# Gate units of the first layer as seven half-size products, and modulation tiles moved to the second layer's projections

## The chip, the cores and the metric

The kernel runs on one core of a Trainium2 chip. TensorE (PE) multiplies, VectorE (DVE) and ScalarE (ACT) work on what it leaves in PSUM, GpSimd (POOL) and SyncE (SP) here only issue DMAs. The metric is the device time of one execution in microseconds, as the median of several runs.

## The reference

Two blocks follow each other, for 256 tokens of width 1024 in float32. The first has two transformer layers over 256 latent and 256 context tokens; in the second layer only the latent tokens are still needed.

```python
def trunk_layer(h_lat, h_ctx, c, c_ctx, w_mod, b_mod, ...):
    m_lat = (jax.nn.silu(c) @ w_mod + b_mod)[:, None, :]
    m_ctx = jax.nn.silu(c_ctx) @ w_mod + b_mod
    sh1, sc1, g1, sh2, sc2, g2 = jnp.split(m_lat, N_MOD, -1)
    ...
    u_lat = h_lat * (1.0 + sc1) + sh1
    y_lat, y_ctx = token_mixers(u_lat, u_ctx, w_in, ...)
    h_lat = layer_norm(DN_ALPHA * h_lat + g1 * y_lat, ln1_g, ln1_b)
    u_lat = h_lat * (1.0 + sc2) + sh2
    h_lat = layer_norm(DN_ALPHA * h_lat + g2 * expert_choice_ffn(u_lat, ...), ln2_g, ln2_b)
    ...

def merge_branches(branches, gate_logits, w_branch, w_out):
    gates = jax.nn.sigmoid(gate_logits)
    merged = gates[..., :D_MODEL] * (branches[0] @ w_branch[0])
    for i in range(1, N_BRANCH):
        merged = merged + gates[..., i * D_MODEL:(i + 1) * D_MODEL] * (branches[i] @ w_branch[i])
    return merged @ w_out
```

The gate logits are 4096 columns of `u @ w_in`. `c` and `c_ctx` are the conditions; six vectors of 1024 per layer come from them by the modulation weights `w_mod`.

## The kernel before

Activations lie with features on partitions: `h` and `u` are 128 x 8 x 512, eight tiles of 128 features, the latent tokens in columns 0 to 255 and the context tokens in 256 to 511 (T = 512 in layer 1, T = 256 in layer 2). All weights of TensorE come as **units** of 1 MB (128 x 8 x 256: 1024 inputs, 256 outputs) through `ring`, eight slots; SP fetches unit n+8 when TensorE has used unit n (`units_used`). A few units of the expert stages are **parked** elsewhere in SBUF by POOL's queue (`park`).

A layer goes: projections (`prepare`: queries, keys, values and the Fourier branch, unit by unit), then `mix_branches`, then the output projection with its normalization, then the experts.

`mix_branches` runs 16 **chunks**. In chunk c TensorE multiplies gate unit c with `u` (L1047, two halves j of 128 outputs, into the banks `gb` and `gb + 1`), and then a quarter of a branch's weights with the branch (L1068, into `wb` and `wb + 1`). Between them lie the steps of attention: `attend(i)` turns the probabilities of pair i (L990), mixes the values of pair i-1 (L1003) and makes the scores of pair i+1 (L977). Layer 1 has 24 pairs, so two in each of the chunks 0 to 11 and none after. ScalarE takes exponents (L1757), copies turned probabilities (L1771) and takes the tanh of each half of the gate out of PSUM into `gate` (L1799). VectorE makes the softmax (L2447 to L2462), copies mixed values (`keep`, L2471) and merges: (tanh + 1) times the branch product, into `merged` (L2482 for the first four chunks, L2487 and L2488 after).

The **modulation** vectors not yet known are made on VectorE beside all this: 80 tiles of 128 features. One tile is 512 KB of turned weights; `tensor_tensor_reduce` multiplies it with the conditions, spread over all partitions, and sums (L2322 for `c_ctx`, L2325 for `c`). The first 48 tiles need both, the last 32 (second layer, from the first gate vector on) only `c`. POOL fetches them into three slots, and after the last values are mixed into nine. `MOD_PREPARE` tells how many are made at which place of layer 1's projections, `MOD_MIX` how many in each chunk of layer 1: 1, then 3 in each of ten, then 3, 10, 10, 9, 0.

Engines follow the order in which their code is written; semaphores tie them together. Layer 2's chunks 1 to 15 already make a gate unit as **seven products** (`seven_products`): the weights are split into 2 x 2 blocks, the tokens too, and seven products of sums of blocks replace eight.

## Time and profile before

| | us |
|---|---|
| median of 3 runs | 2863.21 (2862.33 to 2864.49) |
| the profiled execution | 2864.46, its span 2862.6 |
| TensorE busy | 2722.6 (95%) |
| VectorE busy | 1350.7 (47%) |
| ScalarE busy | 436.0 (15%) |
| TensorE's granted clock, mean | 0.998 of full speed |

The page's slices are 71.6 us each. A float32 matmul is recorded as two instructions; their modelled ends overlap the next start a little. Timelines count from the start of the span. "[1.96 <-DMA ...]" behind a row is how long the engine sat idle before it, and what ended that.

Stages of the first layer: projections until 141 us, chunks 142 to 488, output projection and normalization to 590, experts and their normalization to 1084; the second layer's projections are 1084 to 1163, and its chunks follow.

### The profile page before, as it was taken

Reading aid. Unit: us, or ns where it says so; the run is one execution under the profiler, and the core shown is the slowest. Engines: PE = TensorE matmul, PEld = TensorE weight load, DVE = VectorE, ACT = ScalarE, POOL = GpSimd, SP = SyncE. Lnnn points to the kernel's source line nnn. Section 1 sums busy time; section 2 is a strip of 40 time slices with the busy share of each in tenths; the row PEclk is TensorE's granted clock in tenths of the full one; section 3 lists DMA queues with packets and bytes.
Section 4 is the critical chain, followed back from the end, with each engine's and each line's share of the span. In section 5 each row is a group of like instructions: output and inputs, shape, how many; then the busy total and the mean of one; then the engine's idle time right before and its main releaser. Section 6 shows DMA issues by size and latency. Waiting matters only on the chain.

```text
span 2862.6 us, 42389 instructions
## 1 busy us (share of the span) xinstructions
PE 2722.6 (95%) x17586; PEld 1977.2 (69%) x17586; DVE 1350.7 (47%) x2753; ACT 436.0 (15%) x873; POOL 75.4 (3%) x137
## 2 busy tenths in 40 slices
PE   7999999998899899999988998899999999999998
PEld 3544444576666567788644444488788998988997
DVE  3856656442222233785411111179734764843763
ACT  0222220210000012231100000011422211122110
POOL 0100002000000000000100000000000000000000
PEclk9999999999999999999999999999999999999999
DMA  9623339379999985233899999954232444333441
GB/s 377 202 103 122 122 128 356 121 317 421 420 407 421 421 348 165 100 115 148 331 421 421 420 384 421 421 203 160 100 134 104 175 163 147 135 140 116 162 162 45
DMA packets 114765, 685.48 MB, mean 239 GB/s; under 512 B 20752, under 2 KB 22032, under 8 KB 39712
## 3 DMA queue, kind: packets, MB, share of 16 engines
q1 hardware_dynamic: 84144, 600.79, 53.1%
q0 software_dynamic: 16992, 69.54, 6.7%
q10 hardware_dynamic: 13456, 12.59, 1.7%
q8 instruction: 139, 2.28, 0.3%
q14 instruction: 34, 0.28, 0.0%
HBM read 679.46 MB, written 3.41 MB: 239 GB/s over the span
## 4 chain that ended last, share of the span: by engine, by line
PE 37%; DMA 14%; DVE 1%; issue 0%; ACT 0%; SPq 0%; DVEq 0%; ACTq 0%
PE ps L780 14%; DMA ring<-units 14%; PE ps L752 11%; PE ps L1527 2%; PE ps L1346 2%; PE ps L1222 2%; PE ps L1488 1%; DMA early_values<-arena 1%; PE ps L1358 0%; PE ps L1378 0%; PE ps L1088 0%; PE ps L815 0%; PE ps L789 0%; PE ps L798 0%; PE ps L1276 0%
## 5 line engine op out<-in xcount | busy, mean ns | idle before, releaser
L1222 PE MATMUL ps<-ring,arena 128*32 128x256 f32 x2928 | 359.8, 382 | 45.9 <-DMA ring<-units 44.4
L1207 PE MATMUL ps<-ring,arena 128*64 128x256 f32 x2960 | 339.3, 381 | 45.3 <-DMA ring<-units 45.1
L1207 PEld LDWEIGHTS ps<-ring,arena 128*64 128x64 f32 x2960 | 227.0, 137 | 148.7 <-issue 65.5
L1222 PEld LDWEIGHTS ps<-ring,arena 128*32 128x32 f32 x2928 | 175.2, 109 | 222.5 <-DMA ring<-units 90.9
L752 PE MATMUL ps<-h,ring 128*128 128x256 f32 (+1 forms) x992 | 246.0, 408 | 3.2 <-ACT h L1706 2.1
L1047 PE MATMUL ps<-u,ring 128*128 128x512 f32 (+1 forms) x544 | 235.1, 586 | 0.5 <-DVE arena L2345 0.5
L752 PEld LDWEIGHTS ps<-h,ring 128*128 128x128 f32 x992 | 186.7, 190 | 61.3 <-issue 34.7
L1047 PEld LDWEIGHTS ps<-u,ring 128*128 128x128 f32 x544 | 102.6, 191 | 126.7 <-issue 125.1
L2681 DVE COPY u<-ps 32x512 f32<-32x512 f32 (+1 forms) x128 | 70.9, 554 | 209.9 <-PE ps L1222 116.9
L752 PE MATMUL ps<-arena,ring 128*128 128x256 f32 x640 | 139.5, 379 | 1.3 <-DVE arena L3115 1.3
L752 PEld LDWEIGHTS ps<-arena,ring 128*128 128x128 f32 x640 | 121.4, 190 | 18.1 <-DVE arena L3008 1.7
L2669 DVE SCALAR_TENSOR_TENSOR arena<-arena,ps 128x256 f32<-128x256 f32 x48 | 20.2, 421 | 233.3 <-ACT arena L1896 233.0
L2673 DVE TENSOR_TENSOR arena<-arena,ps 128x256 f32<-128x256 f32 x48 | 20.2, 421 | 228.8 <-PE ps L1207 124.4
L1896 ACT ACTIVATE arena<-ps 128x256 f32<-128x256 f32 x48 | 18.4, 383 | 550.7 <-PE ps L1222 298.5
L2868 DVE SCALAR_TENSOR_TENSOR arena<-arena,vec 128x256 f32<-128x256 f32 x240 | 97.1, 477 | 0.0
L1068 PE MATMUL ps<-arena 128*128 128x512 f32 (+1 forms) x256 | 90.2, 495 | 1.4 <-DVE arena L2471 1.4
L780 PE MATMUL ps<-arena 128*128 128x128 f32 x768 | 89.7, 275 | 0.0
L780 PEld LDWEIGHTS ps<-arena 128*128 128x128 f32 x768 | 87.7, 192 | 0.0
L780 PE MATMUL ps<-con,arena 128*128 128x128 f32 x720 | 85.3, 274 | 0.0
L2220 DVE TENSOR_TENSOR arena<-ring 128x512 f32<-128x512 f32 x61 | 42.0, 689 | 91.0 <-PE ps L780 91.0
L780 PEld LDWEIGHTS ps<-con,arena 128*128 128x128 f32 x720 | 82.8, 192 | 0.0
L1068 PEld LDWEIGHTS ps<-arena 128*128 128x128 f32 x256 | 46.4, 190 | 43.1 <-issue 40.6
(501 smaller groups left out, 3958.3 us busy)
## 6 DMA issues: line engine op xcount, KB each, us to landing
ring<-units SPq DMA_DIRECT2D x568, 1024.0 KB, 13.4
slots<-turned_mod POOLq DMA_DIRECT2D x62, 512.0 KB, 5.2
arena<-turned_mod POOLq DMA_DIRECT2D x18, 512.0 KB, 11.2
arena<-quarters ACTq DMA_DIRECT2D x32, 256.0 KB, 2.9
arena<-units POOLq DMA_DIRECT2D x7, 1024.0 KB, 7.2
h<-tokens SPq DMA_DIRECT2D x4, 512.0 KB, 12.2
arena<-neighbours ACTq DMA_DIRECT2D x32, 64.0 KB, 8.8
arena<-tokens ACTq DMA_DIRECT2D x1, 2048.0 KB, 14.2
```

The source lines that it names most:

```text
L752: last = nc.tensor.matmul(ps[:, g + j, 0:n], w[:, kt, j * P:(j + 1) * P], rhs[:, q * KT + kt, 0:n], start=(q == 0 and kt == 0), stop=(q == ...
L780: last = nc.tensor.matmul(ps[:, bank, place * P:(place + 1) * P], lhsT[:, k // 2, k % 2, :], rhs[:, k // 2, k % 2, :], start=(q == 0 and k ...
L1047: last = nc.tensor.matmul(ps[:, gb + j, 0:T], w[:, kt, j * P:(j + 1) * P], u[:, kt, 0:T], start=(kt == 0), stop=(kt == KT - 1))
L1068: last = nc.tensor.matmul(ps[:, wb + j, 0:T], quarter[done % 2][:, kt, j * P:(j + 1) * P], branch[:, 2 * br + kt, 0:T], start=(kt == 0), s ...
L1207: last = nc.tensor.matmul(ps[j * slots:(j + 1) * slots, bank, lo:lo + UC], lhsT[:, kt, 0:slots], row_of(w[j], kt), start=(kt == 0), stop=( ...
L1222: last = nc.tensor.matmul(ps[j % 4 * slots:(j % 4 + 1) * slots, banks[j // 4], 0:UC], lhsT[:, kt, 0:slots], row_of(w[j], kt), start=(kt == ...
L1346: last = nc.tensor.matmul(ps[:, g + j, 0:S], w[:, kt, j * P:(j + 1) * P], h[:, kt, 0:S], start=(kt == 0), stop=(kt == KT - 1))
L1488: last = nc.tensor.matmul(ps[:, base + p % 2, 0:S], w[:, kt, p % 2 * P:(p % 2 + 1) * P], mem[:, kt, :], start=(kt == 0), stop=(kt == KT - 1))
L1527: last = nc.tensor.matmul(ps[:, outs[c], j * S:(j + 1) * S], w[:, kt, j * P:(j + 1) * P], mixin[:, q * KT + kt, :], start=(q == 1 and kt = ...
L2220: v.tensor_tensor(two(to[0]), two(w[:, 0:4, P:UC]), two(w[:, 4:8, P:UC]), ALU.add).then_inc(dve_step, 1)
L2681: last = v.tensor_copy(y4[half][CAP * e4:CAP * (e4 + 1), st, :] .rearrange("p (a j n) -> p a j n", j=beside, n=UC)[:, :, j, :], src.rearra ...
L2868: ins = v.scalar_tensor_tensor(conv[:, t, :], src, k, conv[:, t, :], ALU.mult, ALU.add)
```

## The change

**Gate units of layer 1.** Chunks 1 to 15 make their unit with seven products of four matmuls each, 128 x 128 weights by 256 columns: the tokens are cut at column 256 (latent and context), the weights at input 512 and at output 128. VectorE makes four sums of weight blocks for the next unit in each chunk (`first_wide_sums`, `last_wide_sums`) and, once, four sums of token blocks; they lie in ring slots 4 to 7, so units 16 to 34 pass through the four slots 0 to 3 (`slot_of`). The products land in `gb`, `gb + 1`, `wb` and `wb + 1`. ScalarE copies the first out; VectorE adds the rest up (`early_blocks`, `add_fifth`, `late_blocks`) into `gate`; ScalarE then takes the tanh of all 1024 columns in place. The branch product waits for `gates_added`, since it needs the banks `wb`.

TensorE, chunk 1, the first row of each run of matmuls. Before (gates, turn, mix, scores, the second half of the gates, the branch product):

```order
L1047 MATMUL ps<-u,ring 128x512 [waits gate_kept,unit_loaded_0]
...
L1003 MATMUL ps<-arena 64x128 [waits turned_kept]
...
L977 MATMUL ps<-arena 128x512 [waits rotated,exps_ready]
...
L1047 MATMUL ps<-u,ring 128x512 [waits gate_kept]
...
L977 MATMUL ps<-arena 128x256 [waits rotated,exps_ready]
...
L1068 MATMUL ps<-arena 128x512 [waits merged_step,quarter_loaded_1]
```

And now, with the seven products on L1056 (turning is L1020, mixing L1033, scores L1007, the branch product L1124):

```order
L1056 MATMUL ps<-u,ring 128x256 [waits gate_kept,unit_loaded_0]
L1056 MATMUL ps<-u,ring 128x256 x7
L1056 MATMUL ps<-ring 128x256 [waits wide_weight_blocks_summed,wide_token_blocks_summed]
...
L1020 MATMUL ps<-con,arena 128x128 [waits turned_kept,probs_ready]
...
L1007 MATMUL ps<-arena 128x512 [waits rotated,exps_ready]
...
L1056 MATMUL ps<-ring 128x256 [waits merged_step]
...
L1056 MATMUL ps<-ring 128x256 [waits wide_fifth_products_added]
...
L1020 MATMUL ps<-con,arena 128x128 [waits turned_kept,probs_ready]
...
L1124 MATMUL ps<-arena 128x512 [waits gate_blocks_added,quarter_loaded_1]
...
L1056 MATMUL ps<-u,ring 128x256 [waits gate_kept,unit_loaded_1]
```

Three products stand ahead of the first attention step and four behind it, 28 matmuls. Of these four the first waits for the merge that the branch product waited for, the last for VectorE's addition of the product before; and the branch product waits for VectorE's last addition.

VectorE, chunk 1. Before (the end of a softmax, merge, a tile for both conditions, the copy of mixed values, a softmax, two tiles):

```order
L2460 RECIPROCAL small<-small 128x2 [waits exps_ready]
L2462 TENSOR_TENSOR arena<-arena,small 128x1024 [waits dve_step]
L2482 SCALAR_TENSOR_TENSOR h<-arena,ps 128x1024 [waits gate_kept,branch_summed]
L2322 ISA arena,mod<-slots,con,vec 128x1024 [waits unread_products_written,modulation_tile_loaded_0]
...
L2325 ISA slots,mod<-slots,con,vec 128x1024
...
L2471 COPY arena<-ps 128x2x128 [waits values_mixed]
L2448 TENSOR_REDUCE small<-ps 128x2 [waits scores_ready]
...
L2462 TENSOR_TENSOR arena<-arena,small 128x1024 [waits dve_step]
L2322 ISA arena,mod<-slots,con,vec 128x1024 [waits unread_products_written,modulation_tile_loaded_1]
...
L2325 ISA slots,mod<-slots,con,vec 128x1024
...
L2322 ISA arena,mod<-slots,con,vec 128x1024 [waits unread_products_written,modulation_tile_loaded_2]
...
L2325 ISA slots,mod<-slots,con,vec 128x1024
```

And now (L2516 to L2530 softmax, L2550 merge, L2539 copy of mixed values):

```order
L2565 TENSOR_TENSOR ring<-ring 128x512 [waits units_used,unit_loaded_1]
...
L2550 SCALAR_TENSOR_TENSOR h<-arena,ps 128x1024 [waits gate_kept,branch_summed]
L2539 COPY arena<-ps 128x2x128 [waits values_mixed]
L2572 TENSOR_TENSOR ring<-ring 128x512
...
L2579 TENSOR_TENSOR arena<-ps,small 128x2x256 [waits wide_second_and_sixth_products_ready,wide_first_products_kept,merged_step]
L2516 TENSOR_REDUCE small<-ps 128x2 [waits scores_ready,dve_step]
...
L2584 TENSOR_TENSOR arena<-arena,ps 128x256 [waits wide_fifth_products_ready]
...
L2530 TENSOR_TENSOR arena<-arena,small 128x1024 [waits dve_step]
L2589 TENSOR_TENSOR arena<-arena,ps 128x512 [waits wide_third_and_seventh_products_ready,wide_fifth_products_added]
L2592 TENSOR_TENSOR arena<-arena,ps 128x256 [waits units_used,dve_step]
L2593 TENSOR_TENSOR arena<-arena,ps 128x256 [waits dve_step]
L2391 ISA arena,mod<-slots,con,vec 128x1024 [waits unread_products_written,modulation_tile_loaded_0]
```

Two tiles have left. Two weight sums stand inside the first softmax, two behind the copy of mixed values; the additions of blocks stand behind them, inside the second softmax and behind it.

**Modulation tiles.** `MOD_MIX` is now one tile in each of 12 chunks and three in each of the last four; seven more follow the last merge. These are the 48 tiles for both conditions. The other 32 are made in layer 2's projections, `MOD_AGAIN` at the nine places: 5, 5, 4, 7, 0, 4, 0, 7, 0. POOL fetches them (`late_tiles`) from seven slots once layer 2's `u` is ready; four of these are pieces of `h` and `branch` with rows of 1 KB. The conditions are stored to DRAM at the start and loaded back, spread, into the arena. The parked units of place 15, which POOL fetched there before, come after the tiles.

VectorE in layer 2's projections, from the copy L2403 on. Before:

```order
L2403 COPY arena<-ps 128x2x256 [waits units_used]
L2352 TENSOR_TENSOR arena<-arena,con 128x1024 [waits halves_swapped]
L2353 TENSOR_TENSOR arena<-arena,con 128x4x256
L2354 TENSOR_TENSOR arena<-arena 128x4x256 [waits dve_step]
L2408 SCALAR_TENSOR_TENSOR arena<-arena,con 128x2048 [waits bias_loaded]
L2343 COPY arena<-ps 64x512 [waits units_used]
```

And now, from the same copy (L2471), the first and later rows of a group of seven tiles (L2394):

```order
L2471 COPY arena<-ps 128x2x256 [waits units_used]
L2421 TENSOR_TENSOR arena<-arena,con 128x1024 [waits halves_swapped]
...
L2476 SCALAR_TENSOR_TENSOR arena<-arena,con 128x2048 [waits bias_loaded]
L2394 ISA h,mod<-h,arena,vec 128x4x256 [waits conditions_loaded,modulation_tile_loaded_4]
...
L2394 ISA arena,mod<-arena,vec 128x4x256 [waits conditions_loaded,modulation_tile_loaded_5]
...
L2394 ISA slots,mod<-slots,arena,vec 128x1024 [waits conditions_loaded,modulation_tile_loaded_0]
...
L2394 ISA h,mod<-h,arena,vec 128x4x256 [waits conditions_loaded,modulation_tile_loaded_3]
...
L2412 COPY arena<-ps 64x512 [waits units_used]
```

The copies of the last keys and values (L2343, now L2412) stand behind seven more tiles.

**The ring.** Units 36 to 39 are fetched after the last merge, and 35 to 39 stand behind the wait for unit 31 in SP's queue. POOL's memory load and the parked units after it now wait for 48 tiles, the last of which is made after the last merge.

```diff
-MOD_MIX = (1,) + 10 * (3,) + (3, 10, 10, 9, 0)
+MOD_MIX = 12 * (1,) + 4 * (3,)
+MOD_AGAIN = (5, 5, 4, 7, 0, 4, 0, 7, 0)
+GATES, NARROW = 15, 35
...
+        late_conditions = part(13824, 4, S)
+        tile_slots = [slots[:, s, :] for s in range(MOD_SLOTS)]
+        late_slots = ([x.rearrange("p (a n) -> p a n", n=S) for x in tile_slots] +
+                      [h[:, 0:4, S:], h[:, 4:8, S:], branch[:, 0:4, S:], branch[:, 4:8, S:]])
...
+        wide_token_sums = [part(1024 * (i % 2), 4, S, of=ring[:, 4 + i // 2, :]) for i in range(4)]
+        wide_weight_sums = [[part(4 * P * i, 4, P, of=ring[:, 7 - q, :]) for i in range(4)] for q in range(2)]
...
+            for n in range(2 * RING, NARROW + 5):
+                if n < 2 * RING + RING // 2:
+                    sp.wait_ge(units_used, n - RING + 1)
+                elif n <= NARROW:
+                    sp.wait_ge(units_used, n - RING // 2 + 1)
+                else:
+                    sp.wait_ge(merged_step, 16)
+                sp.dma_start(ring[:, slot_of(n), :], units[n]).then_inc(loaded[n % RING], 16)
...
+            def late_tiles():
+
+                pool.wait_ge(u_ready, 2 * KT)
+                for n in range(MOD_TILES - MOD_BOTH):
+                    s = n % LATE_SLOTS
+                    if n >= LATE_SLOTS:
+                        pool.wait_ge(mod_taken, MOD_BOTH + n - LATE_SLOTS + 1)
+                    pool.dma_start(late_slots[s], ap["turned_mod"][MOD_BOTH + n].rearrange("p (a n) -> p a n", n=S))\
+                        .then_inc(mod_loaded[s], 16)
...
+            pool.dma_start(ap["late_conditions"], conditions[0][0:1, 0, :]).then_inc(conditions_stored, 16)
...
+                    pool.dma_start(late_conditions.rearrange("p a n -> p (a n)"), bass.AP(ap["late_conditions"].tensor, 0, [[0, P], [1, D]]))\
+                        .then_inc(conditions_loaded, 16)
                     pool.dma_start(con[:, FIRST:], ap["constants"][:, FIRST:]).then_inc(constants_again, 16)
-                    park(15)
...
+                if l == 0:
+                    late_tiles()
+                    park(15)
...
+                    w = unit()
+                    s, t = wide_weight_sums[c % 2], wide_token_sums
+
+                    def product(bank, half, lhsT, rhs):
+                        for k in range(4):
+                            last = nc.tensor.matmul(ps[:, bank, half * S:(half + 1) * S], lhsT[:, k, :], rhs[:, k, :],
+                                                    start=(k == 0), stop=(k == 3))
+                        return last
+
+                    pe.wait_ge(gate_kept, 2 * c)
+                    product(gb + 1, 0, w[:, 0:4, 0:P], u[:, 0:4, 0:S]).then_inc(wide_first_ready, 1)
+                    product(gb, 0, w[:, 4:8, 0:P], u[:, 4:8, 0:S])
+                    pe.wait_ge(wide_tokens_summed, 1)
+                    pe.wait_ge(wide_weights_summed, c)
+                    product(gb, 1, s[1], t[1]).then_inc(wide_early_ready, 1)
+                    attend(2 * c)
+                    pe.wait_ge(merged_step, c)
+                    product(wb + 1, 1, s[0], t[0]).then_inc(wide_fifth_ready, 1)
+                    product(wb, 1, s[2], t[2])
+                    product(wb, 0, s[3], u[:, 4:8, S:]).then_inc(wide_late_ready, 1)
+                    pe.wait_ge(wide_fifth_added, c)
+                    product(wb + 1, 0, w[:, 4:8, P:UC], t[3]).then_inc(units_used, 1)
...
+                    elif chunk:
+                        gate_products(chunk)
...
+                    elif l == 0:
+                        pe.wait_ge(gates_added, chunk)
...
+                        exps(2 * chunk)
+                        act.wait_ge(wide_first_ready, chunk)
+                        A(first_product_kept, ps[:, gb + 1, 0:S], ACT.Copy).then_inc(wide_first_kept, 1)
+                        next_quarter(chunk)
+                        copies(2 * chunk)
+                        exps(2 * chunk + 1)
+                        copies(2 * chunk + 1)
+                        count.skip(units_used, 1)
+                        act.wait_ge(gates_added, chunk)
+                        A(gate[:, :, 0:T], gate[:, :, 0:T], ACT.Tanh, scale=0.5).then_inc(gate_kept, 2)
...
+                    if j < MOD_BOTH:
+                        dve.wait_ge(mod_loaded[j % MOD_SLOTS], 16 * (j // MOD_SLOTS + 1))
+                        tile, by = tile_slots[j % MOD_SLOTS], modulated_tiles["from"][:, 0, :]
+                    else:
+                        s, times = (j - MOD_BOTH) % LATE_SLOTS, (j - MOD_BOTH) // LATE_SLOTS + 1
+                        dve.wait_ge(mod_loaded[s], 16 * (times + (MOD_BOTH // MOD_SLOTS if s < MOD_SLOTS else 0)))
+                        dve.wait_ge(conditions_loaded, 32)
+                        tile, by = late_slots[s], late_conditions
...
-                    if l == 0:
-                        modulation_tiles(MOD_PREPARE[place])
+                    modulation_tiles((MOD_AGAIN if l else MOD_PREPARE)[place])
...
+                def first_wide_sums(c):
+                    n, to = GATES + c, wide_weight_sums[c % 2]
+                    w = ring[:, slot_of(n), :].rearrange("p (k c) -> p k c", c=UC)
+                    dve.wait_ge(loaded[n % RING], 16 * (n // RING + 1))
+                    dve.wait_ge(units_used, max(n - 1, GATES))
+                    v.tensor_tensor(to[0], w[:, 0:4, P:UC], w[:, 4:8, P:UC], ALU.add).then_inc(dve_step, 1)
+                    v.tensor_tensor(to[2], w[:, 0:4, 0:P], w[:, 0:4, P:UC], ALU.subtract)
+                    dve.wait_ge(dve_step, at(dve_step))
+
+                def last_wide_sums(c):
+                    n, to = GATES + c, wide_weight_sums[c % 2]
+                    w = ring[:, slot_of(n), :].rearrange("p (k c) -> p k c", c=UC)
+                    link(v.tensor_tensor(to[1], to[0], w[:, 0:4, 0:P], ALU.subtract))
+                    v.tensor_tensor(to[3], w[:, 4:8, 0:P], to[1], ALU.subtract).then_inc(wide_weights_summed, 1)
+
+                def early_blocks(chunk):
+                    dve.wait_ge(merged_step, chunk)
+                    dve.wait_ge(wide_first_kept, at(wide_first_kept))
+                    dve.wait_ge(wide_early_ready, at(wide_early_ready))
+                    link(v.tensor_tensor(gate[:, :, 0:S], ps[:, gb, :].rearrange("p (a n) -> p a n", n=S),
+                                         wide(first_product_kept, [P, 2, S]), ALU.add))
+
+                def add_fifth():
+                    dve.wait_ge(wide_fifth_ready, at(wide_fifth_ready))
+                    v.tensor_tensor(second, third, ps[:, wb + 1, S:], ALU.add).then_inc(wide_fifth_added, 1)
+
+                def late_blocks():
+                    dve.wait_ge(wide_fifth_added, at(wide_fifth_added))
+                    dve.wait_ge(wide_late_ready, at(wide_late_ready))
+                    link(v.tensor_tensor(gate_blocks[:, S:3 * S], gate_blocks[:, S:3 * S], ps[:, wb, :], ALU.add))
+                    dve.wait_ge(units_used, at(units_used))
+                    count.skip(units_used, -1)
+                    link(v.tensor_tensor(fourth, third, ps[:, wb + 1, S:], ALU.add))
+                    v.tensor_tensor(third, third, ps[:, wb + 1, 0:S], ALU.add).then_inc(gates_added, 1)
...
+                        softmax(2 * chunk, (lambda: first_wide_sums(chunk + 1)) if chunk < 15 else None)
+                        if chunk == 0:
+                            x, s = u, wide_token_sums
+                            link(v.tensor_tensor(s[0], x[:, 0:4, S:], x[:, 0:4, 0:S], ALU.subtract))
+                            link(v.tensor_tensor(s[1], x[:, 4:8, S:], s[0], ALU.subtract))
+                            v.tensor_tensor(s[2], x[:, 4:8, S:], x[:, 0:4, S:], ALU.subtract)
+                            v.tensor_tensor(s[3], x[:, 4:8, 0:S], s[1], ALU.subtract).then_inc(wide_tokens_summed, 1)
...
+                        if chunk < 15:
+                            last_wide_sums(chunk + 1)
+                        if chunk:
+                            early_blocks(chunk)
+                            softmax(2 * chunk + 1, add_fifth)
+                            late_blocks()
+                        else:
+                            softmax(2 * chunk + 1)
                         modulation_tiles(MOD_MIX[chunk] - MOD_MIX[chunk] // 2, chunk)
...
+                if l == 0:
+                    modulation_tiles(MOD_BOTH - sum(MOD_PREPARE) - sum(MOD_MIX), 16)
```

## Rows read from the trace of the kernel before

**Rows 1.** page, part 2: busy share of the 16 DMA engines, 40 slices

```profile
DMA  9623339379999985233899999954232444333441
```

**Rows 2.** TensorE's timeline, two full chunks: start, us, line, operation, count

```profile
235.97 7.03 PE L1047 MATMUL ps<-u,ring 128*128 128x512 f32 x16
...
259.91 7.03 PE L1047 MATMUL ps<-u,ring 128*128 128x512 f32 x16
```

**Rows 3.** TensorE's timeline, chunks 12 to 15 and the next stage

```profile
418.51 7.03 PE L1047 MATMUL ps<-u,ring 128*128 128x512 f32 x16
...
436.46 13.90 PE L1047 MATMUL ps<-u,ring 128*128 128x512 f32 x32
...
487.96 34.50 PE L752 MATMUL ps<-h,ring 128*128 128x512 f32 x80
```

**Rows 4.** groups by form, TensorE, 163.4 to 418.5: busy, mean; idle before

```profile
L990 PE MATMUL ps<-con,arena 128*128 128x128 f32 x129 | 22.7, 282 | 4.2 <-ACT arena L1771 3.6
```

**Rows 5.** TensorE's timeline, layer 2's second and third projection

```profile
1106.80 13.98 PE L752 MATMUL ps<-u,ring 128*128 128x256 f32 x64
1120.62 2.74 PE L925 MATMUL ps<-arena,con 128*128 128x256 f32 x8
```

**Rows 6.** page, part 5: costliest groups

```profile
L2220 DVE TENSOR_TENSOR arena<-ring 128x512 f32<-128x512 f32 x61 | 42.0, 689 | 91.0 <-PE ps L780 91.0
```

**Rows 7.** VectorE's timeline, chunks 4 and 5

```profile
232.55 0.70 DVE L2447 TENSOR_TENSOR ps<-ps,con 128x512 f32<-128x512 f32 x1 [1.83 <-PE ps L977]
...
237.10 1.23 DVE L2462 TENSOR_TENSOR arena<-arena,small 128x1024 f32<-128x1024 f32 x1
...
252.02 1.28 DVE L2322 CUSTOM_DVE_ANT_0 arena<-slots,con,vec 128x1024 f32<-128x1024 f32 x1
...
254.43 0.08 DVE L2325 DVE_READ_ACCUMULATOR2_ANT mod<- 128x1 f32 x1
```

**Rows 8.** page, part 6: DMA issues, count, KB each, median us to landing

```profile
slots<-turned_mod POOLq DMA_DIRECT2D x62, 512.0 KB, 5.2
```

**Rows 9.** DMA view, 119 to 122, same columns

```profile
slots<-turned_mod POOLq DMA_DIRECT2D x1, 512.0 KB, 7.6
```

**Rows 10.** VectorE's timeline, output projection of layer 1

```profile
501.97 1.66 DVE L2553 SCALAR_TENSOR_TENSOR u<-ps,mod,arena 128x256 f32<-128x256 f32 x4 [8.73 <-PE ps L752]
```

**Rows 11.** TensorE's timeline before the first gate

```profile
141.60 1.13 PE L977 MATMUL ps<-arena 64*128 64x512 f32 x4 [3.72 <-issue]
```

**Rows 12.** VectorE's timeline before it

```profile
127.75 1.28 DVE L2322 CUSTOM_DVE_ANT_0 h<-slots,arena,vec 128x1024 f32<-128x1024 f32 x1 [1.96 <-DMA slots<-turned_mod]
```

**Rows 13.** POOL's timeline

```profile
120.13 0.53 POOL L625 DMA_DIRECT2D slots<-turned_mod  x1 [4.21 <-DVE mod L2325]
```

**Rows 14.** VectorE's timeline, layer 2's projections

```profile
1107.00 2.79 DVE L2343 COPY arena<-ps 64x512 f32<-64x512 f32 x4 [13.22 <-PE ps L899]
...
1113.91 0.69 DVE L2373 COPY arena<-ps 128x512 f32<-128x512 f32 x1 [3.35 <-PE ps L752]
1120.82 0.69 DVE L2379 COPY arena<-ps 128x512 f32<-128x512 f32 x1 [6.21 <-PE ps L752]
1123.46 1.82 DVE L2384 TENSOR_SCALAR arena<-ps 128x512 f32<-128x512 f32 x2 [1.95 <-PE ps L925]
...
1137.41 2.79 DVE L2343 COPY arena<-ps 64x512 f32<-64x512 f32 x4 [6.87 <-PE ps L899]
...
1146.04 0.69 DVE L2403 COPY arena<-ps 128x512 f32<-128x512 f32 x1 [3.89 <-PE ps L752]
...
1160.06 2.80 DVE L2343 COPY arena<-ps 64x512 f32<-64x512 f32 x4 [7.59 <-PE ps L899]
```

**Rows 15.** TensorE's timeline, layer 2's first gate

```profile
1163.61 3.72 PE L1047 MATMUL ps<-u,ring 128*128 128x256 f32 x16 [0.51 <-DVE arena L2345]
```

**Rows 16.** busy us by engine, TensorE's clock, DMA share, GB/s, 1086 to 1104

```profile
1086.00:1104.00 18.00, 18.00 (x83) 12.10 (x82) 4.66 (x11) 0.00 (x0) 2.87 (x5) 1.00 1.00 308
```

**Rows 17.** VectorE's timeline, the first modulation tile

```profile
61.55 1.28 DVE L2322 CUSTOM_DVE_ANT_0 h<-slots,arena,vec 128x1024 f32<-128x1024 f32 x1 [9.58 <-DMA slots<-turned_mod]
```

82 lines of the change are left out of this document (38 added, 44 removed).

## The prediction

> **What bounds the kernel now.** I read the page's slices first, then TensorE's timeline, and only then VectorE's. The DMA row [rows 1] says that the expert stages are bound by DMA (nines) and the rest is not. Layer 1's sixteen gate chunks (142 to 488 us) lie outside the nines. There TensorE runs without a hole: from the first half of a gate unit to the next unit's is 23.94 us [rows 2], the last three chunks take 17.17 us each [rows 3], and all that TensorE waits for in eleven chunks is 3.6 us, for ScalarE's copies [rows 4]. So a column taken off TensorE there comes off the time, as long as VectorE follows. What comes after (output projection, norm, experts) starts when it is reached, and the ring's fetches start by what TensorE has used; time won early therefore moves the DMA-bound stage forward as a whole.
>
> **Part 1, the products.** A gate unit is 32 records of 512 columns: 13.90 us busy, 13.73 to the next start (17.17 less the branch product's 3.43). A record of 256 columns comes every 13.82/64 = 0.216 us [rows 5]; 7 products of 4 tiles, two records each, are 56 records, 12.09 us. That saves 1.64 us in each of 15 chunks: **24.5 us**. Weight loads don't spoil it, since those 64 records loaded 64 weights as well.
>
> **Part 2, TensorE's old waits.** The 3.6 us [rows 4] arise because ScalarE runs the gate's tanh just before its copy of the turned probabilities. The tanh now stands behind the copies, and the small copy of the first product is 3 us before them. I take **3.4 us** gained, bounds 0 and 3.6.
>
> **Part 3, VectorE's new work per chunk.** Four weight sums of 512 columns at 0.69 [rows 6], 2.8 us; two block sums of 512 and three of 256 columns (0.69 and about 0.45 with their links), 2.7 us. Against it two of the three modulation tiles leave, at 2.41 us a tile while both products are made (the last two starts of [rows 7]). The load is thus about even, and what counts is order. I walked a full chunk from its start on TensorE. TensorE: three products until 5.2, attention 8.4, three products 13.6, the last product 15.3, attention 18.5, branch product 21.9. VectorE: softmax ends by 3.0; merge, two over 1024 columns like the 1.23 us of 237.10 [rows 7], by 5.5, wanted at 8.4; it waits for the mixing, copies it at 7.2; weight sums 8.7; first block sum 9.4; a masked softmax of 5.8 us (232.55 to 238.33 [rows 7]) 15.2, with the fifth product's addition inside it, in the time that ScalarE's exponents take; the last three additions 16.8. TensorE wants their result at 18.5: 1.7 us to spare, and the probabilities (15.2, wanted at 15.3) just in time. The tile ends at 19.2, after the scores (18.6), which costs nothing since those probabilities are wanted only at 5.2 of the next chunk. In a chunk with half the keys the sums are ready at 15.6 and wanted at 16.5. Chunk 0 has the four token sums (1.23 each) as well; its second softmax ends 1.7 us later than before, and TensorE wants it 2.4 later. So nothing in chunks 0 to 11, with 0.1 to 1.7 us in hand.
>
> **Part 4, chunks 12 to 15.** No attention is left to cover the last additions. TensorE ends the fourth product, VectorE adds twice (0.45 + 0.42), TensorE starts 1.2 us after it could have. Two tiles (4.8), the next weight sums (1.4) and the merge (2.5) then end 5.3 us into the next chunk, where TensorE wants them at 5.2; in chunk 12 the value copy, a tile and the sums hold the fifth product's addition to 11.3, wanted at 11.0. Chunk by chunk 17.75, 16.95, 16.95, 16.7 us, against 69.45 before [rows 3] less four times 1.64: **5.5 us** given back, so these four gain next to nothing. Bounds: 4.8 (the additions alone) and 8.
>
> **Part 5, the tail.** Seven tiles of 2.41 us follow the last merge, 17 us or, with three slots refilled in 5.2 to 7.6 us [rows 8, 9], up to 22. VectorE's first residual was taken 14 us into the output projection (501.97, after 8.73 us idle [rows 10]) and becomes critical only after the second, at 34 us, where TensorE sums the folded pairs. With 3.8 us ahead of the tail and 4.4 behind it, it ends at 30 at the latest: nothing, but if that cover went, each us late would be one us lost. Five ring units come at once in the same place; they are first used 60 us later. POOL's memory and parked units start some 20 us later and have 30 us left.
>
> **Part 6, before the first chunk.** Layer 1's projections end on VectorE: TensorE waits 3.72 us at 141.60 [rows 11], and VectorE had waited 1.96 us [rows 12] for a tile that took 7.6 us to land beside a ring unit [rows 9]. That unit (number 21) is now fetched only when chunk 2 has used unit 17. The tile then lands in time. VectorE's next fixed point, TensorE's last keys and values at 134.3, leaves 1.5 us; the small DMA ahead of the first tile on POOL's queue takes back 0.5 (a DMA issue there takes 0.53 [rows 13]). **1.0 us** gained, bounds -0.6 and 1.6.
>
> **Part 7, layer 2's projections.** 32 single tiles, each 1.21 us (half of a pair), 38.6 us, go between VectorE's copies, in groups of 5, 5, 4, 7, 4 and 7. Its idle times there are in [rows 14]. After the first keys: 5 tiles (6.0) into 3.35 leave 2.7 late; 4 tiles (4.8) into 6.21, 1.35 late; 1.95 idle absorbs this with 0.6 to spare. Then 7 tiles (8.4) into 6.87, 1.6 late; 4 into 3.89, 2.6 late; 7 into 7.59, **3.6 us late** at the last keys and values. TensorE stands right behind: at 1163.61 it already waits for those copies [rows 15]. The first group has 13.22 us before 1107.00 if its tiles are there. But DMA is full there, share 1.00 from 1086 to 1104 at 308 GB/s [rows 16], with bias rows, constants and parked units; 1 MB of it leaves (the parked units now come after the tiles), the broadcast conditions (0.5 MB) and the tiles come in. Up to the fifth tile that is 2.0 MB more, 6.8 us at 308 GB/s, on a load that was worked off at 1104; the ring and the bias rows bear a part of the delay. I let the fifth tile land between 1107 and 1110 and the group end about 3 us late. Less the 0.6: 2.4. Sum **6.0 us** lost; bounds 3.6 (tiles in time) and 12 (the first tiles at start waited 9.58 us for DMA [rows 17]).
> [...]
>
> **Sum.** 24.5 + 3.4 - 5.5 + 1.0 - 6.0 = 17.4 us off. The profiled execution took 2864.46 us, 1.9 more than its span of 2862.6 and 1.25 more than the median of 2863.21. From its own time the sum gives 2847.1; as the median of several runs, 2845.8. I say **2846**.
>
> **Rivals.** *Faster*: the tiles land in time and part 7 is 3.6, part 4 4.8: 20.5 off, 2843; with the last group partly absorbed, 2840. For it: POOL issues the tiles 5 us before their first use. Against: [rows 16].
> *The gates half lost*: VectorE lies a microsecond or two behind my walk, and the last additions are late in chunks 1 to 11 too. The margin is 0.9 us in half chunks. At the same 1.2 us a chunk, 11 x 1.2 = 13.2: 2859. For it: its order is fixed and its softmax waits for ScalarE inside, where any delay is passed on. Against: the walk's durations are those of [rows 6, 7]. In half chunks alone it would be 2852.
> *Slower than before*: layer 2's tiles come one by one. VectorE's order is fixed, so the last keys and values wait for tile 32 of 32. At an interval t the last is done at 1090 + 32t, and TensorE is late by that less 1160. To lose the 23.4 us won elsewhere and 5.7 more, t must pass 3.1 us. With seven slots that is a landing time of 22 us each; at 4 us (28 us landing) the stall is 58 us and the time 2898. For it: four of seven slots have rows of 1 KB in pieces, and DMA is full at the start. Against: the median of 5.2 us [rows 8], and 7.6 beside a ring unit [rows 9].
> *The products don't get cheaper*: 256 columns cost more than half of 512 when the operands are sums. Then only parts 2, 4, 6, 7 act: 2870. Against: [rows 5], 64 of them in a row at 0.216 us.
>
> **How the numbers follow.** Forecast (2841 to 2851) 0.62; faster rival 0.12; half lost (2851 to 2861) 0.17; about even 0.04; both slower ones 0.05. A measurement of this kernel tells about 0.2%, 5.7 us, from no change: faster than 2857.5 has 0.87, same 0.08, slower 0.05. The range 2838 to 2856 leaves out the upper end of the third case and the last two, some 0.17, and takes in the bounds of parts 4, 6 and 7.
>
> **What would show it.** Right: TensorE's full chunks at 22.0 us and half ones near 20, with no wait before the branch product until chunk 12; then one of 1.0 to 1.2 us in each of the last four; the first gate at 140.6; TensorE idle 5 to 7 us before layer 2's first gate, released by VectorE's copy; VectorE waiting for DMA in the first group of tiles. Wrong: waits on VectorE before the branch product in chunks 1 to 11 (part 3); a wait on VectorE in the output projection (part 5); more than 12 us before layer 2's first gate, with VectorE waiting for tiles in every group (part 7); or a DMA-bound stage that doesn't start earlier by what was won.

## The result: 0.15% slower, outside the range

| | before | after |
|---|---|---|
| median of 20 runs, us | 2863.46 (2860.33 to 2867.34, and one run of 4312.39) | 2867.70 (2865.06 to 2870.90) |
| ratio, 95% interval | | 1.0015 (1.0008 to 1.0022) |
| the profiled execution, its span | 2864.46, 2862.6 | 2869.37, 2867.4 |
| TensorE busy | 2722.6 | 2705.5 |
| VectorE busy | 1350.7 | 1429.2 |
| TensorE's granted clock, mean | 0.998 | 0.993 |

The forecast was 2846, the range 2838 to 2856. TensorE does 17 us less work and the time is 4 us longer, so the question is where some 22 us of waiting came from. The difference of 4 us is small, but its interval leaves out 1. The first thing to make is a table of stages, from the starts of the same five instructions on TensorE in both timelines (first scores of layer 1, its output projection, layer 2's first projection, its first gate, its output projection):

| stage, us | before | after | difference | forecast |
|---|---|---|---|---|
| up to the first scores | 141.60 | 144.56 | +2.96 | -1.0 |
| sixteen chunks of layer 1 | 346.36 | 321.89 | -24.47 | -22.4 |
| output projection, experts, norm | 596.41 | 594.88 | -1.53 | 0 |
| layer 2's projections | 79.24 | 104.90 | +25.66 | +6.0 |
| layer 2's chunks | 174.12 | 175.77 | +1.65 | 0 |
| the rest | 1524.87 | 1525.40 | +0.53 | 0 |

The gates came out as forecast, and everything won there was lost in layer 2's projections.

Two smaller differences are the clock's. Chunk 0, for which the sum had no term, takes 25.47 us instead of 26.42: before, the granted clock was 0.50 from 144 to 146 us, behind TensorE's wait of 3.72 us at the first scores [rows 11], and the 16 matmuls there took 8.83 us; in the changed kernel the clock stays at 1.00 and they take 7.13. Before:

```profile
142.66 8.83 PE L1047 MATMUL ps<-u,ring 128*128 128x512 f32 x16
```

In layer 2's chunks it is the other way round: the changed kernel's clock is 0.52 from 1178 to 1180 us and 0.62 in the next two, where before it is 1.00 from 1172 to 1182, and that is the 1.65 us.

### The profile page after: what moved, and what is told of

It reads as the page before. It is cut to its first block, busy times and chain, and to the rows that moved or that the text cites. A ratio compares the mean times of both kernels' runs of the same rounds, so it can differ in the third digit from the quotient of the medians.

```text
span 2867.4 us, 43285 instructions
## 1 busy us (share of the span) xinstructions
PE 2705.5 (94%) x17946; PEld 2046.6 (71%) x17946; DVE 1429.2 (50%) x2892; ACT 441.4 (15%) x873; POOL 80.4 (3%) x139
## 4 chain that ended last, share of the span: by engine, by line
PE 37%; DMA 14%; DVE 1%; issue 0%; ACT 0%; SPq 0%; DVEq 0%; ACTq 0%
PE ps L810 14%; DMA ring<-units 13%; PE ps L782 11%; PE ps L1278 2%; PE ps L1583 2%; PE ps L1402 2%; PE ps L1544 1%; DMA early_values<-arena 1%; PE ps L1414 0%; PE ps L1434 0%; PE ps L1144 0%; PE ps L845 0%; PE ps L819 0%; PE ps L828 0%; PE ps L1374 0%
## 5 line engine op out<-in xcount | busy, mean ns | idle before, releaser
L1056 PE MATMUL ps<-ring 128*128 128x256 f32 x480 | 111.8, 382 | 0.0
L1056 PEld LDWEIGHTS ps<-ring 128*128 128x128 f32 x480 | 90.1, 190 | 18.0 <-issue 6.0
L1124 PE MATMUL ps<-arena 128*128 128x512 f32 (+1 forms) x256 | 91.5, 501 | 5.9 <-DVE arena L2593 3.4
L810 PEld LDWEIGHTS ps<-arena 128*128 128x128 f32 x768 | 87.7, 192 | 0.0
L1056 PE MATMUL ps<-u,ring 128*128 128x256 f32 x360 | 82.6, 379 | 0.0
## 6 DMA issues: line engine op xcount, KB each, us to landing
ring<-units SPq DMA_DIRECT2D x568, 1024.0 KB, 13.4
arena<-neighbours ACTq DMA_DIRECT2D x32, 64.0 KB, 17.6
```

Of the source, the lines that this page charges most:

```text
L810: last = nc.tensor.matmul(ps[:, bank, place * P:(place + 1) * P], lhsT[:, k // 2, k % 2, :], rhs[:, k // 2, k % 2, :], start=(q == 0 and k ...
L1056: last = nc.tensor.matmul(ps[:, bank, half * S:(half + 1) * S], lhsT[:, k, :], rhs[:, k, :], start=(k == 0), stop=(k == 3))
L1124: last = nc.tensor.matmul(ps[:, wb + j, 0:T], quarter[done % 2][:, kt, j * P:(j + 1) * P], branch[:, 2 * br + kt, 0:T], start=(kt == 0), s ...
```

## The profile after

**The chunks.** TensorE's timeline, the start of chunks 4 to 7 (the columns are start, us, line, operation, count):

```profile
231.84 3.62 PE L1056 MATMUL ps<-u,ring 128*128 128x256 f32 x16
...
253.76 3.62 PE L1056 MATMUL ps<-u,ring 128*128 128x256 f32 x16
...
275.46 3.62 PE L1056 MATMUL ps<-u,ring 128*128 128x256 f32 x16
...
295.45 3.62 PE L1056 MATMUL ps<-u,ring 128*128 128x256 f32 x16
```

Chunks 4 and 5 take 21.92 and 21.70 us (23.94 before for chunk 4, [rows 2]; 22.0 forecast), a half one 19.99 (20 forecast). The groups by form from 163.4 to 398 us show what is left of TensorE's waits there, 0.6 us where [rows 4] had 4.2, and that the products wait for nothing:

```profile
L1056 PE MATMUL ps<-ring 128*128 128x256 f32 x352 | 82.5, 382 | 0.0
...
L1020 PE MATMUL ps<-con,arena 128*128 128x128 f32 x136 | 23.7, 282 | 0.6 <-ACT arena L1827 0.3 <-DVE arena L2530 0.2
```

**The last chunk and the tail.** TensorE's timeline, then VectorE's:

```profile
449.56 3.62 PE L1056 MATMUL ps<-u,ring 128*128 128x256 f32 x16
...
462.94 3.67 PE L1124 MATMUL ps<-arena 128*128 128x512 f32 x8 [1.13 <-DVE arena L2593]
466.45 34.50 PE L782 MATMUL ps<-h,ring 128*128 128x512 f32 x80
```

```profile
489.56 0.49 DVE L2661 TENSOR_TENSOR small<-vec,mod 128x128 f32<-128x128 f32 x2
...
501.84 0.69 DVE L2214 TENSOR_SCALAR small<-ps 128x512 f32<-128x512 f32 x1 [3.96 <-PE ps L835]
```

The branch product waits 1.13 us for the last addition, as in the forecast's part 4. The seven tiles behind the last merge are over 23 us into the output projection (489.56 is VectorE's first instruction behind them), and at 501.84 it is VectorE that waits, 3.96 us, for TensorE: the cover held.

**The first projections.** VectorE's first tile and first copy of keys, and what TensorE did with it; then engines' busy time, TensorE's clock (the number behind ACT and POOL), DMA share and GB/s, two stretches of 2 us:

```profile
62.60 1.28 DVE L2391 CUSTOM_DVE_ANT_0 h<-slots,arena,vec 128x1024 f32<-128x1024 f32 x1 [10.38 <-DMA slots<-turned_mod]
```

```profile
72.94 16.99 PE L782 MATMUL ps<-u,ring 128*128 128x512 f32 x32 [3.15 <-DVE arena L2414]
```

```profile
72.00:74.00 2.00, 1.06 (x2) 0.55 (x3) 1.99 (x4) 0.00 (x0) 0.00 (x0) 0.54 1.03 318
74.00:76.00 2.00, 2.00 (x4) 0.95 (x3) 2.00 (x5) 0.84 (x1) 0.35 (x1) 0.50 0.98 370
```

The first tile is 1.05 us later than at 61.55 [rows 17], TensorE waits 3.15 us for the first keys instead of 1.82, and after that longer pause the granted clock is 0.50 until about 79 us. The same 32 matmuls that took 14.00 us take 16.99. That is 1.3 plus 3.0 us. TensorE's wait at the first scores is 1.3 us shorter (2.40 instead of 3.72), so a forecast gain of 1.0 has turned into a loss of 3.0.

**Layer 2's projections.** TensorE's timeline:

```profile
1083.77 13.98 PE L782 MATMUL ps<-u,ring 128*128 128x256 f32 x64
1117.42 5.46 PE L955 MATMUL ps<-arena,con 128*128 128x256 f32 x8 [19.68 <-ACT arena L1899]
1122.67 7.43 PE L925 MATMUL ps<-u,ring 128*128 128x512 f32 x16
...
1166.23 3.72 PE L1101 MATMUL ps<-u,ring 128*128 128x256 f32 x16 [3.24 <-DVE arena L2414]
```

One wait of 19.68 us, and its releaser is ScalarE, not VectorE: L955 needs the squares of queries and keys (L1899). After it the clock is low again, 0.50 from 1117 to 1123 us (5.46 and 7.43 us for what took 2.74 and 7.03, 3.1 us), and the wait before the first gate is 3.24 us where it was 0.51 [rows 15]. 19.7 + 3.1 + 2.7 are 25.5 of the 25.66 us. Now ScalarE, whose row "ACTq" is the time in which its sequencer was issuing DMAs; first before:

```profile
1084.36 21.71 ACTq L1726 DMA_DIRECT2D arena<-neighbours  x16
1106.10 1.10 ACTq L1718 DMA_DIRECT2D arena<-quarters  x2
1110.59 1.28 ACT L1659 ACT_TABLE_LOAD   x1 [25.69 <-DVE small L2258]
...
1112.41 1.04 ACT L1835 ACTIVATE arena<-arena 128x1024 f32<-128x1024 f32 x1
```

and after:

```profile
1061.32 46.21 ACTq L1782 DMA_DIRECT2D arena<-neighbours  x16
1107.56 6.82 ACTq L1774 DMA_DIRECT2D arena<-quarters  x2
1114.41 1.28 ACT L1715 ACT_TABLE_LOAD   x1 [52.56 <-issue]
...
1116.24 1.04 ACT L1899 ACTIVATE arena<-arena 128x1024 f32<-128x1024 f32 x1
```

Before, ScalarE was through with its issues 3.4 us before VectorE had the data for it, and 13.4 before TensorE wanted the squares (1120.62, [rows 5]). Now the sixteen issues of bias rows hold it for 46 us, and its squares stand behind them. What lay on the DMA queues in the 46 us from the start of the stage (queue, packets, MB, share of 16 engines; then issues: count, KB each, median us to landing), before (1084 to 1130):

```profile
q1 hardware_dynamic: 720, 5.24, 30.7%
q0 software_dynamic: 608, 2.88, 19.1%
q10 hardware_dynamic: 4640, 1.57, 17.1%
...
ring<-units SPq DMA_DIRECT2D x5, 1024.0 KB, 6.6
...
arena<-neighbours ACTq DMA_DIRECT2D x16, 64.0 KB, 4.8
```

and after (1061 to 1107):

```profile
q0 software_dynamic: 2676, 10.51, 65.0%
q1 hardware_dynamic: 720, 5.24, 29.3%
q10 hardware_dynamic: 2533, 0.61, 6.9%
...
ring<-units SPq DMA_DIRECT2D x5, 1024.0 KB, 9.1
...
arena<-neighbours ACTq DMA_DIRECT2D x16, 64.0 KB, 23.0
```

q0 is POOL's queue, q1 SP's, q10 ScalarE's. SP's five ring units are a little slower to land and all their packets still get through. ScalarE's queue suffers most: of its 4640 packets only 2533 get through (240 bytes each on average), beside POOL's packets of 3.9 KB, where before 4140 were through in the first 23 us (1084 to 1107); a transfer of bias rows lands after 23.0 us instead of 4.8.

## The experiments

Two theories. **Q**: the tiles' traffic slows the bias rows, ScalarE can't leave its issuing, and TensorE waits for the squares behind it. **L**: it is VectorE's load and its fixed order, and ScalarE's wait only lies over it. Stages of all kernels, from the same five instructions as above, beside the time:

| kernel | median | ratio to before (95%) | to first scores | chunks | layer 2's projections | ScalarE issues 16 rows in |
|---|---|---|---|---|---|---|
| after | 2867.70 | 1.0015 (1.0008 to 1.0022) | 144.56 | 321.89 | 104.90 | 46.21 |
| e1 left out | 2839.89 | 0.9917 (0.9902 to 0.9932) | 140.28 | 322.83 | 79.25 | 22.64 |
| e2 not fetched | 2847.62 | 0.9944 (0.9929 to 0.9960) | 142.44 | 322.83 | 82.33 | 18.68 |
| e3 tiles after bias | 2860.21 | 0.9988 (0.9978 to 0.9997) | 142.15 | 321.88 | 97.24 | 18.30 |
| e4 store behind | 2866.36 | 1.0011 (1.0002 to 1.0020) | 142.07 | 324.02 | 103.94 | 46.30 |
| e5 no bias rows | 2849.74 | 0.9951 (0.9934 to 0.9968) | 142.52 | 321.89 | 85.87 | none |
| e6 fourteen late | 2846.39 | 0.9940 (0.9923 to 0.9956) | 140.33 | 329.76 | 79.24 | 16.41 |
| e7 all in layer 1 | 2877.23 | 1.0052 (1.0035 to 1.0069) | 139.78 | 339.48 | 79.37 | 21.00 |
| e8 twenty late | 2837.81 | 0.9914 (0.9901 to 0.9928) | 140.38 | 322.70 | 79.24 | 18.25 |
| e9 light twelve | 2843.98 | 0.9932 (0.9919 to 0.9946) | 139.69 | 323.44 | 82.91 | 17.40 |
| e10 twenty at once | 2843.38 | 0.9935 (0.9921 to 0.9949) | 140.09 | 323.59 | 79.24 | 28.73 |
| e11 bias behind | 2864.47 | 1.0004 (0.9995 to 1.0014) | 142.44 | 321.90 | 100.60 | later, beside the tiles |

### e1: without the 32 tiles

```diff
-                    late_tiles()
...
+            v.memset(mod[:, 16 + MOD_BOTH:, 0:1], 0.0)
...
-                    modulation_tiles((MOD_AGAIN if l else MOD_PREPARE)[place])
+                    if l == 0:
+                        modulation_tiles(MOD_PREPARE[place])
...
-                    dve.wait_ge(mod_taken, MOD_TILES)
```

> The changed kernel without its 32 single modulation tiles: neither fetched nor multiplied, so the modulation vectors of layer 2 from its first gate vector on are zero (one small memset) and the output is another. The parked units of place 15 go out at once, as before the change. If layer 2's projections alone ate the gain: TensorE's span from their start to the first gate of layer 2 falls from 104.9 us to the 79.2 of the kernel before, and with the 1.6 us that the low clock costs in the chunk after, the time is about 2867.7 - 25.7 - 1.6 = 2840. If something else in the change also costs there (parked units, conditions from DRAM, the narrow ring), it stays above 2846.

Measured 2839.9, stage 79.25. All of the loss in layer 2's projections belongs to the tiles; parked units, conditions and narrow ring cost nothing there. The 1.6 us in the chunks behind stayed (175.71 us, against 174.12 before), so they do not belong to the tiles. This run's first scores came at 140.28, where the forecast's part 6 had 140.6 for the first gate.

### e2: tiles multiplied but not fetched

```diff
-                    pool.dma_start(late_slots[s], ap["turned_mod"][MOD_BOTH + n].rearrange(...))
+                    pool.dma_start(late_slots[s][:, 0:1, 0:16], ap["turned_mod"][MOD_BOTH + n, :, 0:16].rearrange(...))
...
+                        dve.wait_ge(keys_stored, 16 * hosted[0])
```

(The last line makes VectorE's late tiles wait for POOL's store of the late units, which stands ahead of the tiles on POOL's queue.)

> The 32 single tiles are multiplied, but only 8 KB of each 512 KB is fetched, so VectorE multiplies what lies in the slots and the output is another. VectorE's load stays, the DMA load goes. Theory Q (the tiles' DMA traffic slows the 16 bias DMAs on ScalarE's queue, ScalarE's squares stand behind them, TensorE waits for the squares): ScalarE's issuing falls from 46 us back to about 22, TensorE's wait of 19.7 us goes, the stage takes 79.2 plus the 3.6 that VectorE's copies are late at its end, about 83; time 2843 to 2846. Theory L (it is VectorE's load of 38.6 us in a fixed order, whatever the DMA does): the stage stays above 95 us and the time above 2856.

ScalarE's and TensorE's timelines:

```profile
1060.97 18.68 ACTq L1782 DMA_DIRECT2D arena<-neighbours  x16
```

```profile
1143.31 5.41 PE L1101 MATMUL ps<-u,ring 128*128 128x256 f32 x16 [3.60 <-DVE arena L2415]
```

VectorE's load alone adds 3.1 us (82.33 less 79.24; TensorE waits 3.60 instead of 0.51), where the lower bound of part 7 was 3.6. L is out as the main cause. The median is at 2847.6, 1.6 over what Q allowed. Its trace shows two places for that: the first scores come at 142.44, 2.2 us later than in e1, and the 16 matmuls behind this wait took 5.41 us instead of 3.72.

### e3: the tiles wait for the bias rows

```diff
                 pool.wait_ge(u_ready, 2 * KT)
+                pool.wait_ge(bias_loaded, 16 * 16 * 2)
```

> One wait more on POOL's queue: the 32 tiles are fetched only when layer 2's bias rows have landed. Theory Q: ScalarE has issued its rows within about 22 us, the wait of TensorE for its squares (19.7 us) goes; VectorE gets its first tile at about 1088 instead of 1075.7 and from then on is what TensorE waits for; by my walk the first gate of layer 2 comes at about 1156 instead of 1166, time 2857, bounds 2850 and 2862. Theory L (VectorE's tiles alone): all starts 12 us later on VectorE, first gate at 1172 or later, time 2872 or more.

VectorE's first tile, then TensorE:

```profile
1085.85 1.28 DVE L2395 CUSTOM_DVE_ANT_0 slots<-slots,arena,vec 128x1024 f32<-128x1024 f32 x1 [16.31 <-DMA slots<-turned_mod]
```

```profile
1102.87 4.98 PE L956 MATMUL ps<-arena,con 128*128 128x256 f32 x8 [6.33 <-ACT arena L1900]
...
1157.37 5.92 PE L1102 MATMUL ps<-u,ring 128*128 128x256 f32 x16 [9.04 <-DVE arena L2415]
```

The issuing is back at 18.3 us, and 7.5 us of the time are gone, 3 us fewer than expected. What remains is VectorE: it waits 16.31 us for the first tile with the copy of the keys behind it, and ScalarE's squares now wait for that copy (in its timeline the releaser of the squares has changed from "issue" to VectorE). So a third route to the same wait exists: tiles that are late at the first place.

### e4: the small store behind three tiles

```diff
-            pool.dma_start(ap["late_conditions"], conditions[0][0:1, 0, :]).then_inc(conditions_stored, 16)
-            modulation_tiles(0, MOD_BOTH)
+            modulation_tiles(0, MOD_SLOTS)
+            pool.dma_start(ap["late_conditions"], conditions[0][0:1, 0, :]).then_inc(conditions_stored, 16)
+            modulation_tiles(MOD_SLOTS, MOD_BOTH)
```

> The small store of the conditions goes out behind the first three modulation tiles on POOL's queue instead of ahead of them. The changed kernel was 3.0 us behind at layer 1's first gate: its first tiles landed 1.1 us later, TensorE's wait for the first keys and values was 3.15 instead of 1.82 us, and after it the granted clock fell to 0.5 for some 6 us. If the store is the cause of both: the wait is 1.8 again, the clock stays up, the first gate comes at 141.6 or earlier, and the time is 3 to 4.5 us lower, 2863 to 2865. If the tiles are late for another reason (the ring's units), nothing changes.

TensorE's timeline:

```profile
71.73 14.00 PE L783 MATMUL ps<-u,ring 128*128 128x512 f32 x32 [1.81 <-DVE arena L2415]
```

The wait and the clock here are as before the change, but the median fell by 1.3 us only, not by 3 to 4.5, and with two medians whose runs overlap (2864.94 to 2869.39 and 2865.06 to 2870.90) even that is hardly a difference. The trace is of the slowest of e4's eleven runs, 2869.39, and shows where what was won here can go again. VectorE waits for two more tiles, 2.76 us at 82.93 and 1.71 us at 91.96 (in e8, with the store in the same place, 1.93 us for the first and nothing for the second), and is late at the last keys and values. TensorE's timeline:

```profile
142.07 2.08 PE L1008 MATMUL ps<-arena 64*128 64x512 f32 x4 [4.12 <-issue]
144.08 9.07 PE L1102 MATMUL ps<-u,ring 128*128 128x512 f32 x16
```

It waits 4.12 us at the first scores instead of 2.40, and the clock is 0.50 behind it until 148 us. That is why the chunks took 324.02, 2.1 us more. The first scores come between 140.3 and 144.6 us in the six traces with the store ahead, and between 139.7 and 142.1 in the six others; single executions of each overlap. At the first keys, over all traces: with the store ahead of the tiles (after, e1, e2, e3, e5, e11) this wait is 1.93 to 3.15 us, and the 32 matmuls take 14.00 twice, 15.70 three times and 16.99 once; with the store behind or absent (e4, e6 to e10) it is 1.38 to 1.85, and 14.00 six times. So the store costs up to 1.3 us at this wait, and the clock fell behind it in four of six traces with the store ahead and in none of the other six; the 3.0 us in the profile above are the largest of six cases. That the store makes the fall likely is a guess from these few.

### e5: without the bias rows

```diff
-                load_bias(l)
+                if l:
+                    load_quarter(16)
+                    load_quarter(17)
+                else:
+                    load_bias(l)
...
-                dve.wait_ge(bias_loaded, 16 * 16 * (l + 1))
+                dve.wait_ge(bias_loaded, 16 * 16)
```

> The changed kernel without layer 2's 16 loads of bias rows on ScalarE's queue (the rows of what lies there are used, so the output is another); the 32 tiles are fetched and multiplied as in the changed kernel. It takes away the suspected hold-up itself. Theory Q (ScalarE can't get to its squares, since it is still issuing the rows): TensorE's wait of 19.7 us for ScalarE's squares is gone or under 2 us, because ScalarE is free from 1062 on. What then remains over the 79.2 us of before is VectorE's share alone: its tiles come 2 to 4 us late in three groups, and its copy of the last projection before the normalization was 10 us late in the changed kernel. From that copy on I walk: first gate about 7 to 10 us later than without tiles, stage 87 to 90, time 2849 to 2852. Theory L (VectorE and the tiles' DMAs set the stage, ScalarE's wait only covers it): TensorE waits as long as before, only with VectorE as the releaser; stage over 98, time over 2860.

TensorE's timeline from 1050 on has one wait up to the first gate:

```profile
1145.08 5.26 PE L1101 MATMUL ps<-u,ring 128*128 128x256 f32 x16 [7.14 <-DVE arena L2418]
```

The 19.68 us are gone though all 32 tiles are fetched and multiplied: **Q is shown** from both sides (e2 takes away the traffic, e5 the rows). And the stage is 85.87, 6.6 us over before (1.1 under the 87 to 90 of the expectation), where the forecast had 6.0 for VectorE's share.

### e11: the bias rows behind the squares

```diff
-                load_bias(l)
+                if l == 0:
+                    load_bias(l)
...
                     last.then_inc(halves_swapped, 1)
+                    if l and kind == 0:
+                        load_bias(l)
```

> The changed kernel with all its work; only ScalarE's 16 issues of layer 2's bias rows (and the two quarters) stand behind its squares, inverse roots and first copies instead of ahead of them. Theory Q: ScalarE is idle when its squares are due, TensorE's wait of 19.7 us goes, and the stage starts like that of the kernel without bias rows (85.9 us). New risk, in the same place: the rows are issued from about 1112 us on, beside the later tiles, and VectorE wants them at 1131; if issuing takes 18 us, as without tiles beside it, nothing is added (time 2849 to 2852), if it takes 46 us as in the changed kernel, VectorE and then TensorE are up to 25 us late (time up to 2876), with VectorE idle at the addition of the bias rows. I take 20 to 25 us of issuing: 2850 to 2856. Theory L: as the changed kernel, 2866 or more, with TensorE waiting before that point.

VectorE's timeline, the addition of the bias rows; then ScalarE's:

```profile
1145.83 2.29 DVE L2479 SCALAR_TENSOR_TENSOR arena<-arena,con 128x2048 f32<-128x2048 f32 x1 [15.75 <-DMA arena<-neighbours]
```

```profile
1111.42 20.59 ACTq L1782 DMA_DIRECT2D arena<-neighbours  x11
1132.05 8.68 ACTq L1774 DMA_DIRECT2D arena<-quarters  x2
```

The wait for the squares went as Q says, with all rows and all tiles still fetched: only ScalarE's order was changed, so it was the issuing ahead of the squares that held them. A new wait of the same size took its place, 21.87 us of TensorE before the first gate: issued in 24 us beside the second round of tiles, the rows landed 15.75 us after VectorE wanted them. 2864.5 is no better than before the change and 3.2 us under the changed kernel. My 2850 to 2856 was wrong by supposing that the issue's end is the landing: VectorE waited until 1145.8 for rows whose issuing ended at 1132. With this traffic, reordering ScalarE's queue alone won 3.2 us and no more.

### e6, e7: more tiles in layer 1

```diff
-MOD_MIX = 12 * (1,) + 4 * (3,)
+MOD_MIX = (1,) + 11 * (2,) + (4, 5, 5, 5)     # e6: 66 tiles in layer 1
+MOD_MIX = (1,) + 11 * (2,) + (4, 6, 7, 8)     # e7: all 80
-MOD_AGAIN = (5, 5, 4, 7, 0, 4, 0, 7, 0)
+MOD_AGAIN = (0, 2, 4, 3, 0, 2, 0, 3, 0)       # e6; e7: none
```

e6 has the edits of e3 and e4 too; e7 has no store and fetches no tiles in layer 2.

> Eighteen of the 32 single tiles are made in layer 1 instead: two tiles in each of chunks 1 to 11, 4, 5, 5, 5 in the last four, seven singles behind the last merge; 14 are left for layer 2's projections (2, 4, 3, 2, 3, none before the first keys), fetched after the bias rows; the small store stands behind the first three tiles. VectorE was idle 4.1 to 8.5 us in each of chunks 1 to 11, so one tile of 2.41 us more costs at most 0.5 us in each of five full chunks. If DMA on two queues and VectorE's order in layer 2 are what ate the gain, layer 2's stage takes 79 to 83 and the time is 2838 to 2845. If the tiles in the chunks push the last additions late (1.2 us and more in each of 11 chunks), it is 2853 or more.

> All 80 tiles in layer 1 and none in layer 2's projections, the seven products as in the changed kernel: two tiles in each of chunks 1 to 11, 4, 6, 7, 8 in the last four, 15 singles behind the last merge. No conditions through DRAM. Layer 2's stage is then the 79.2 us of before. Price in layer 1: as before up to chunk 11; in chunks 13 to 15 VectorE has 9.7 us of tiles per chunk where 7.2 us fit, about 2 us lost in each of two or three; the tail of 18 us (15 singles of 1.21) is behind 34.5 us of output projection. Time 2838 to 2846. If the output projection waits for VectorE (the tail too long) or for the ring's units (7.5 MB of tiles beside them at full DMA load), it is 2850 or more, with that wait in its trace.

e6 took 2846.4 us, 1.4 over its range, though layer 2's stage is the 79.24 of before; e7 took 2877.2, slower than the changed kernel. Both have the second tile in chunks 1 to 11 for almost nothing (0.5 us of new waits in one chunk). The last four chunks take it badly: in e6 TensorE waits 2.35 us for the fifth product's addition in chunk 12, and the clock falls behind it (0.50 from 411 to 417 us). In e7 the chunks take 17.6 us more than in the changed kernel, and the tail 21.7 more (616.53 instead of 594.88 from the output projection to layer 2). TensorE, VectorE, and one stretch of 10 us:

```profile
532.43 2.07 PE L831 MATMUL ps<-arena,con 128*128 128x512 f32 x2 [18.68 <-DVE arena L2208]
```

```profile
505.42 1.28 DVE L2390 CUSTOM_DVE_ANT_0 slots<-slots,con,vec 128x1024 f32<-128x1024 f32 x1 [2.48 <-DMA slots<-turned_mod]
```

```profile
500.00:510.00 10.00, 10.00 (x25) 4.42 (x24) 3.39 (x5) 0.00 (x0) 1.06 (x2) 1.00 1.01 422
```

Fifteen singles were to take 18 us. Six of the last eight, from 501.65 to 520.52 us, started 3.8 us apart, five of them after some 2.5 us of waiting for DMA. DMA is full there, with ring units beside them (share 1.01 and 422 GB/s above), and a tile landed 9.7 us after its issue (median, 496 to 520), in three slots. They start 22 to 41 us into the output projection; in the changed kernel the tail is over 23 us into it. This is the forecast's own warning of part 5, and I had priced the tail in VectorE's time alone.

### e8, e9, e10: the better split

```diff
-MOD_MIX = 12 * (1,) + 4 * (3,)
+MOD_MIX = (1,) + 11 * (2,) + (3, 3, 3, 3)     # e8, e10: 60 tiles in layer 1
+MOD_MIX = (1,) + 11 * (2,) + (1, 3, 3, 3)     # e9: 57
-MOD_AGAIN = (5, 5, 4, 7, 0, 4, 0, 7, 0)
+MOD_AGAIN = (0, 3, 4, 5, 0, 3, 0, 5, 0)       # e8, e10
+MOD_AGAIN = (0, 3, 5, 5, 0, 4, 0, 6, 0)       # e9
```

e8 and e9 have the edits of e3 and e4 too, e10 that of e4 alone.

> Like the run with fourteen late tiles, but 20 tiles are left for layer 2's projections (3, 4, 5, 3, 5 of them from the first keys on, none before), fetched after the bias rows, and chunks 12 to 15 have three tiles each, as in the changed kernel; two tiles in each of chunks 1 to 11; seven tiles and one more behind the last merge. With fourteen late tiles the stage took 79.24 us, so nothing was lost there, but the last four chunks took 7.3 us longer than the changed kernel's. Expected: chunks in 322 to 323 us as in the changed kernel, first gate of layer 1 at 140.3, layer 2's projections 79.2 to 81. Time 2839 to 2842. If 20 tiles are too many for VectorE's gaps, the stage is 82 to 85 and the time 2843 to 2846.

> As the run with twenty late tiles, with two tiles fewer in chunk 12 (one instead of three), seven behind the last merge and 23 in layer 2 (3, 5, 5, 4, 6). In chunk 12 the copy of mixed values, a tile and the sums held the fifth product's addition back: it took 17.84 us where chunks 13 to 15 take 16.89. If that is VectorE's order, chunk 12 falls to 16.9 and the rest stays, 0.9 us off; three more tiles in layer 2 may take it back (0 to 3.6). Time 2838 to 2844.

> As the run with twenty late tiles, but the tiles are fetched at once, not behind the bias rows. Only seven slots are filled then (3.7 MB) until VectorE takes the first at about 1090. Theory Q by bytes: those 3.7 MB at the 370 GB/s that DMA moved there put the end of ScalarE's issuing at about 1090 instead of 1080, before its squares are due (TensorE wants them at 1094 to 1097), so the time is that of the other run within 1.5 us. If the mere presence of a third busy queue starves ScalarE's (issuing 46 us as in the changed kernel), TensorE waits 10 us and more for ScalarE again and the time is 2850 or more.

TensorE's timeline of e8, the last branch product of layer 1 and the first gate of layer 2:

```profile
459.57 3.67 PE L1127 MATMUL ps<-arena 128*128 128x512 f32 x8 [1.13 <-DVE arena L2596]
```

```profile
1137.54 3.72 PE L1104 MATMUL ps<-u,ring 128*128 128x256 f32 x16 [0.51 <-DVE arena L2417]
```

**e8 takes 2837.8 us, 0.9% less than the kernel before** (1.2 us under its range) and less than the changed one: the chunks keep their gain, and layer 2's stage is the 79.24 us of before. Three more tiles (e9) are too many: VectorE makes TensorE wait 4.18 us at the first gate. e9 also answers a question on chunk 12: with one tile instead of three it takes 17.63 us instead of 17.84, so most of what it takes over the 16.89 of the next ones is not VectorE's order; the last mixing of values (0.6 us on TensorE) stands in it. The 0.2 us are lost again in chunk 0, where the clock falls behind the 2.40 us at the first scores (0.50 from 142 to 144 us; 8.83 us for 16 matmuls that take 7.13 in e8). e10's profiled execution is as fast as e8's, with the issuing at 28.73 us, between the 18 us without tiles beside it and 46 with them, as theory Q by bytes has it. But its five times spread from 2838.6 to 2851.6 and the median is 5.6 us over e8's, where 1.5 was expected, so the cover may be nearly used up without the wait for the bias rows. Which wait grows in the longer executions no trace shows; that stays open.

## Why the prediction was wrong

**Parts 1, 2 and 3, right.** Chunks 1 to 11 took 250.49 us before and 227.92 after, 22.6 less; 11 times 1.64 and 3.4 are 21.4. I can't place the other 1.2. Chunk 0 brought another 0.95, which is the clock's and so luck (e1, whose clock is low there, takes 0.94 more in its chunks). With it the chunks come out 2.1 better than forecast. VectorE had its last addition done at 270.30 in a full chunk where TensorE wanted it at 271.93: 1.6 us in hand, 1.7 in the walk.

**Part 4, right in the sum.** 68.50 us for four chunks against 69.45, so 5.6 given back (5.5). The reading of chunk 12 in it was wrong: no wait for the fifth product stands there.

**Part 5, right**, with 3 us of cover left: VectorE ended its part of the sums at 497.9, TensorE took them at 500.78. e7 shows the other side of the condition that was named there.

**Part 6, wrong by 4 us in the profile.** The tile wait at 127.75 [rows 12] did vanish, and where the clock doesn't fall and no other tile is late, the first scores come at 140.3 (e1, e6, e8), as forecast; in e2 and e4 the clock holds at the first keys too, and late tiles bring them at 142.4 and 142.1. The store ahead of the tiles was priced at its issue (0.5); the first tile came 1.05 later, and the clock fell behind the wait of 3.15 us that came of it. No term of the sum had a clock in it.

**Part 7, wrong, and with it the forecast.** The step that failed is the sentence on DMA: "the ring and the bias rows bear a part of the delay". It names the bias rows and stops. The next question was not asked: who issues them, what stands behind them on that engine, and how much time it has. ScalarE issues them, its squares stand behind, and the row of the kernel before (21.71 us of issuing, over 3.4 us before VectorE's data) was in the trace of before and went into no term; VectorE alone was walked. The forecast is off by 22 us, and 19.7 of them (25.66 less 6.0) lie in this stage, where the sum had nothing for a wait that took 19.68. The signs that the forecast named for it missed as well: TensorE was idle for 3.24 us before the first gate, not 5 to 7 and not over 12, and the loss stood 49 us earlier. VectorE's share was near: 6.0 forecast, 6.6 in e5; with tiles in time 3.6 forecast (the walk's own numbers give 3.4), 3.1 in e2. In the 46 us POOL's queue moved 2676 packets and ScalarE's 2533, almost one for one, and POOL's are sixteen times as long (3.9 KB and 240 bytes): 10.51 MB against 0.61. As a mean over the 16 engines, one of ScalarE's packets passed each of them every 0.29 us (16 engines times 46 us, over 2533); at that pace its 290 packets for each engine (4640 over 16) would have taken 84 us. They took about 59, for 912 of them passed in the 2.6 us from 1114.4 on, with only 136 of POOL's beside them. ScalarE's issuing ended at 1114.4, with 3187 packets passed, so it was some 1450 ahead of the transfers; what decides how far it can be, no run shows. POOL's queue, to which the forecast looked, moved 10.5 of the 16.4 MB, and VectorE took the fifth tile at 1084.1, which is 1107.1 in the time of before (the stage starts 23.0 us earlier), at the early end of the 1107 to 1110 forecast. The 20 us lay with ScalarE's queue.

**The rivals.** "Slower than before" was given 0.05 with another mechanism, single tiles coming every 3.1 us or more; the 32 tiles did not come like that (26 of them stood ready or came within 1 us). Its condition named the wrong engine, but its argument, a fixed order behind a full DMA, was the true one. By the forecast's own bands 2867.7 counts as "same", which had 0.08.

## What to carry to other kernels

Before work is moved into a stage, list every engine that issues DMAs there, what compute stands behind these issues, and how early it is now done: here sixteen issues took 21.71 us before and 46.21 beside POOL's packets of 3.9 KB, and the queue with the shortest packets, 240 bytes, paid most. A gap in one engine's timeline has to be measured with the bytes of the work as well: the 32 tiles cost the stage 3.1 us without their bytes (e2) and 25.66 with them; 20 tiles fitted, fetched behind the bias rows (79.24 us), and 23 (82.91) or 32 (97.24) did not. And a change that gains on one engine should be split so that each stage is filled to its own cover, then measured stage by stage, since the total (+4 us) showed nothing of a gain of 24 and a loss of 26.

## What the runs showed of the hardware

- Sixteen issues of 64 KB, in packets of some 240 bytes, held ScalarE's sequencer for 16.4 to 18.7 us with little beside them (e2, e3, e6, e8, e9), 21.0 to 22.6 with the parked units (before, e1, e7), 28.7 with seven tiles in flight (e10), 46.2 and 46.3 with all 32 tiles (the changed kernel, e4). The squares behind them in ScalarE's order started at 1116.24 in the changed kernel, 1.8 us after the last issue ended; in e11, with the issues behind the squares, TensorE's wait of 19.68 us for them was gone.
- TensorE's granted clock fell to 0.50 behind some pauses of 2 to 4 us and not behind others: 3.15 us idle and then 16.99 us for work of 14.00 (the changed kernel); 2.09 and 15.70 (e3); 2.57 and 14.00 (e2). Behind the same 2.40 us of idle at the first scores 16 matmuls took 8.83 us in e9 and 7.13 in e8. At layer 2's first gate 3.60 us of idle cost 1.7 more in e2, and 3.24 in the changed kernel cost nothing in the next 16 matmuls. So a stall of 3.15 us cost 3.0 more in one execution, and stalls of like length nothing in others. The clock also fell where only shorter pauses stood just before: 0.52 at 1178 us, behind pauses of 1.01 and 0.87 us and 12 us behind that last wait; in the kernel before, pauses of 0.98 and 0.90 in the same place left it at 1.00.
- A shift of the expert stage by 23 us cost nothing: from the output projection to layer 2 it was 596.41 us before, 594.7 to 596.1 in eleven of the twelve others (616.5 in e7, with the wait of its tail).
